# Mixer B of a streaming encoder: window-attention steps two in a turn, and late output projections by halves

## The chip, the cores and the metric

The kernel runs on the 8 NeuronCores of one Trainium2 chip. Each core takes one prompt stream of 2048 frames and one running stream of 64 new frames through the whole network; the cores exchange nothing. The time is device microseconds (us) of the slowest core, and the number compared is the median of several executions. In what follows PE is TensorE, DVE VectorE, ACT ScalarE, POOL GpSimd; PSUM has eight banks, numbered 0 to 7.

## What is computed

Four layers, each a token mixer and a squared-ReLU MLP, with an RMS norm ahead of each. Layers 0 and 2 use mixer A (differential attention), layers 1 and 3 mixer B, which is what the change touches. Cut to its core:

```python
def sink_attn_core(q, k, v, bias, mask, sink):          # mixer B
    s = einsum('bqngd,bknd->bngqk', q, k) * B_HD ** -0.5
    s = s + bias                                        # relative-position bias
    if mask is not None: s = where(mask, s, NEG)
    p = softmax(concatenate([s, sink], axis=-1))[..., :-1]
    return einsum('bngqk,bknd->bqngd', p, v)

def swa_prompt(h, w_qkv, sinks, w_o, table):
    q, k, v = swa_project(h, w_qkv)     # 16 query heads, 2 key/value heads, 64 wide
    ...                                 # chunks of 64: a query sees its own and the two before
    return o.reshape(B, S, 1024) @ w_o, k[:, S - WINDOW:], v[:, S - WINDOW:]

for i in range(4):
    x = x + mixer(rms_norm(x, g_mix[i]))
    x = x + square(relu(rms_norm(x, g_mlp[i]) @ w_up)) @ w_down
```

## The kernel before

**Tiling.** The 2112 tokens of a core are 17 tiles of 128 (the last has 64). The residual `X` and the transposed, normed activations `HT` stay in SBUF. Weights come through a ring of six slots by DMAs that POOL issues. The MLP works on tiles 0 to 7 and then 8 to 16.

**One list sets the order.** `build_order` writes one list of items for the whole program, and every engine walks through this list and issues its part of each item, in the list's order. Each engine is strictly in order, so an item's place in the list is its place on every engine that has a part in it. The planner keeps a clock `clk` of its own: `put(item, ns)` appends an item and moves this clock on; `later(ns, item)` makes an item due at a later clock, and it is appended behind the first `put` that carries the clock past that time; `need` and `need_if` append it at once.

**Mixer B** is written by `stage_B`. A step of `STEPS_B` is a pair of heads `u` (0 to 7) and a block `qq` of 256 queries. The order is: blocks 0 to 3 for every `u`, then blocks 4 to 8 for every `u`; block 8 is the 64 new frames of the running stream, a short step. That is 72 steps in a layer. The items of a step `n`:

- `bqk` (PE, L1088): scores into the two banks `2*(n%2)` and `2*(n%2)+1`, matmuls on array tiles of 64 rows (64*128 in the profile). It waits until ACT has read the scores of step n-2 out of these banks.
- `bexp`: ACT takes the exponential (L1338) into one of four buffers; DVE multiplies it by the bias (L1565; L1560 and L1562 for block 0; L1555 and L1557 for block 8).
- `bpv` (PE, L1110): values and row sums into bank `4 + n%2`, array tiles of 64 columns (128*64 in the profile). It waits for the bias multiply of its own step, and until DVE has read the result of step n-2 out of the bank.
- `bN`: ACT computes the reciprocal of the row sum as Exp(-Ln) (L1346, L1349), and DVE multiplies the values by it into `BOT` (L1572), which frees the bank of `bpv`.

**Fills** are the matmuls over the whole array (128*128) that the planner puts between these: `bQ` (a query projection, 8 matmuls of 512 columns, L1159, copied out by DVE, L1604), `bKV` (keys and values of a tile, 8 of 256 columns, L1123, keys copied by DVE, L1582, values by ACT, L1359), `bKT` (key transposes of two tiles, L1136 and L1587), `bO` (an output projection of a tile: two halves of 8 matmuls of 512, L1173, added to `X` by DVE, L1375). Behind an output projection come the norm for the MLP: `SQ` (ACT, L1275), `HN` (DVE, L1393), `NT` (transposes on PE, L1228, copied by DVE, L1400). All fills use banks 6 and 7 in turn (`banks_of`). The projections of tiles 8 to 16 can start only when the last `u` is done, so they stand at the end of the stage.

**A step before the change** is, in the list: scores of n+1, fills as far as `credit` goes, `bpv` of n-1, then in the next round `bexp` of n+1 and `bN` of n-1. So DVE's multiply for step n-2 stands in the list ahead of the fills of one whole further step before a `bpv` asks for its bank.

Of the kernel before, what the change touches and what calls it, by code (L numbers as in the profile page):

```python
# [18 lines left out]
NT = 17  # L19
# [6 lines left out]
TRAIL = 1  # L26
# [359 lines left out]
def stage_B(order, li):  # L386
    N = len(STEPS_B)
    fills = deque()
    lastu = {}

    def kv(t0, t1):
        for t in range(t0, t1):
            fills.append((("bKV", li, t), 8 * mm_ns(256)))
            if t % 2 == 1 or t == 16:
                fills.append((("bKT", li, t // 2), 4 * mm_ns(128)))

    def q(u, ch):
        fills.append((("bQ", li, u, ch), 8 * mm_ns(512 if ch < 4 else 64)))

    fills.append((("bCL", li), 0))  # L400
    kv(0, 2)
    q(0, 0)
    kv(2, 6)
    q(0, 1)
    kv(6, 8)
    turn = 0

    def norms_before(item):
# [6 lines left out]
    def blocked(item):  # L415
        return item[0] == "bO" and not lastu.get(min(item[2] // 2, 8), 10 ** 9) <= turn

    def give():
        item, ns = fills.popleft()
        norms_before(item)  # L420
        order.put(item, ns)
        if item[0] == "bO":
            order.normalise(("M", li, TG_OF[item[2]]), item[2])
        return ns

    def until(item):
        while item not in order.done:
            give()

    def wanted(n):  # L430
        u, qq, subs = STEPS_B[n]
        until(("bQ", li, u, min(qq // 2, 4)))
        for sub in subs:
            until(("bKC", li) if sub[2] == 17 else ("bKT", li, sub[2] // 2))

    order.put(("EB", li))
    wanted(0)
    order.put(("bqk", li, 0), 230)
    credit, rate = 0.0, 0.0
    late = []  # L440
    for n in range(N + TRAIL + 1):
        turn = n
        if n < N:
            u, qq, subs = STEPS_B[n]
            if n == 0 or STEPS_B[n - 1][0] != u:
                tg = 0 if qq < 4 else 1
                if tg == 0:
                    if u < 7:
                        q(u + 1, 0)
                        q(u + 1, 1)  # L450
                    else:
                        for ch in (2, 3, 4):
                            q(0, ch)
                        fills.append((("bKC", li), 2 * mm_ns(128)))
                    if u < 7:
                        kv(8 + u, 9 + u) if u < 6 else kv(14, 17)
                else:
                    fills.append((("bO", li, u), 16 * mm_ns(512)))
                    if u < 7:
                        for ch in (2, 3, 4):  # L460
                            q(u + 1, ch)
                    else:
                        for t in TG[1]:
                            fills.append((("bO", li, t), 16 * mm_ns(512)))
                total = sum(ns for it, ns in fills if it[0] != "bO" or it[2] < 8)
                rate, credit = total * 1.02 / (4 if tg == 0 else 5), 0.0
            order.put(("bexp", li, n))
        for x in [x for x in late if x[0] <= n]:
            late.remove(x)
            order.put(x[1])  # L470
            u, qq, _ = STEPS_B[x[1][2]]
            if u == 7:
                lastu[qq] = n + 1
        if n + 1 < N:
            wanted(n + 1)
            order.put(("bqk", li, n + 1), 230)
        if n < N:
            credit += rate
        while fills and credit > 0 and not blocked(fills[0][0]):
            credit -= give()  # L480
        if TRAIL <= n < N + TRAIL:
            order.put(("bpv", li, n - TRAIL), 430)
            late.append((n + 1, ("bN", li, n - TRAIL)))
    turn = 10 ** 9
    while fills:
        give()
# [81 lines left out]
def banks_of(items):  # L568
    out, n, up, dn, held = {}, 0, 0, 0, 0
    for it in items:  # L570
# [3 lines left out]
        elif kind in ("KC", "KT", "T", "bKV", "bKT", "bKC", "bQ", "NT"):  # L574
            keys = [it]
        elif kind in ("O", "bO"):
# [36 lines left out]
def _build(nc, es, known):  # L613
# [298 lines left out]
    def tensor_program():  # L912
# [156 lines left out]
        def window_tile(it):  # L1069
# [93 lines left out]
            elif kind == "bO":  # L1163
                t = it[2]
                R = rows(t)
                for k in range(4):
                    wait_ring(("bo", li, k))
                pe.wait_ge(v_fin.sem, v_fin[(li, "bN", STEP_OF_B[(7, min(t // 2, 8))])])
                for dh in range(2):
                    bank = BANK[it + (dh,)]  # L1170
                    take(bank)
                    for kk in range(8):
                        m = pe.matmul(PS[bank][0:R, :], BOT_ap(kk, t * 128, t * 128 + R), ring_o(("bo", li, kk // 2), kk % 2, dh),  # L1173
                                      start=(kk == 0), stop=(kk == 7))
                    m.then_inc(t_fill.sem, t_fill.up((li, "bO", t, dh)))
                    empties[bank] = (v_x, (li, "bO", t, dh))
# [193 lines left out]
    def vector_program():  # L1370
# [13 lines left out]
        for it in ORDER:  # L1384
# [161 lines left out]
            elif kind == "bexp":  # L1546
# [321 lines left out]
```

## Time and profile before

| | us |
|---|---|
| median of 3 runs | 3702.47 (3698.03 to 3703.01) |
| profiled execution | 3706.98 |
| its span on the slowest core (core 1) | 3705.9 |
| spans of all cores | 3685.8 to 3705.9 |
| stage B of layer 1, on core 1 | 1170.1 to 1413.5, 243.4 long |
| stage B of layer 3, on core 1 | 2987.2 to 3231.9, 244.7 long |

The profiled execution took 4.5 us more than the median. A stage B is counted from its first key/value matmul (L1123) to the first MLP matmul of its layer (L1190). Together they are 13% of the span. In a timeline row, the first number is the start in us from the span's start, the second how long the group lasted, and in brackets stands how long the engine was idle ahead of it and who ended this. Matmuls overlap, and their ends are modelled, so the distance between two starts is the better measure on PE.

### The profile page before, as it was taken

What the parts mean: (1) busy time and instruction counts of PE and PEld (TensorE: products, weight loads), DVE (VectorE), ACT (ScalarE), POOL (GpSimd) and SP (SyncE); (2) the same over time, 40 slices, a digit from 0 to 9 for tenths busy, and PEclk for the clock granted to TensorE, in tenths of its full rate; (3) what the DMA queues carried; (4) which work ended last, traced back from release to release, by engine and by line L of the source; (5) the groups of instructions that cost most, each with busy time, mean ns of one, the idle gap of its engine ahead of it and who ended that gap; (6) DMA issues with size and microseconds to landing.
All of it is one profiled execution on the core that took longest, in us unless ns stands there. A gap on an engine that the chain in (4) does not pass through costs nothing.

```text
span 3705.9 us, 76474 instructions; the slowest of 8 cores (3685.8 to 3705.9 us)
## 1 busy us (share of the span) xinstructions
PE 3435.0 (93%) x25628; PEld 1859.9 (50%) x25628; DVE 1908.6 (52%) x3636; ACT 1461.6 (39%) x2767; POOL 769.2 (21%) x1232
## 2 busy tenths in 40 slices
PE   5899898899999999999999898979999989999999
PEld 3665564444444554444456565644444445444444
DVE  5445557544435675454354545574454456643444
ACT  3555566222213762131236565652131247512222
POOL 2454453111111001010134454421101000001110
PEclk8999999999998999999999999999999989999999
DMA  7432331264635214554552332304454522256563
GB/s 149 65 59 43 57 60 31 29 86 55 89 49 67 38 19 55 82 81 57 83 70 57 54 62 48 63 13 64 60 82 56 82 36 32 26 83 85 99 91 83
DMA packets 354980, 231.54 MB, mean 62 GB/s; under 512 B 95114, under 2 KB 313204, under 8 KB 354612
## 3 DMA queue, kind: packets, MB, share of 16 engines
q0 software_dynamic: 275648, 173.24, 36.5%
q1 hardware_dynamic: 78964, 53.42, 4.7%
q8 instruction: 229, 3.75, 0.4%
q14 instruction: 139, 1.14, 0.1%
HBM read 356.17 MB, written 43.78 MB: 108 GB/s over the span
## 4 chain that ended last, share of the span: by engine, by line
PE 81%; DVE 7%; issue 6%; ACT 4%; DMA 1%; POOL 1%; DVEq 0%; ACTq 0%; SPq 0%; POOLq 0%
PE ps L1212 25%; PE ps L1190 22%; PE ps L1026 6%; PE ps L981 6%; PE ps L951 4%; PE ps L1173 3%; PE ps L998 3%; PE ps L1064 3%; DVE X L1375 2%; PE ps L1159 2%; PE ps L1228 1%; PE ps L1110 1%; DVE ARENA L1393 1%; DMA RING<-mlp_w_down 1%; ACT ARENA L1275 1%
## 5 line engine op out<-in xcount | busy, mean ns | idle before, releaser
L1212 PE MATMUL ps<-RING,ARENA 128*128 128x512 bf16 (+1 forms) x4352 | 952.7, 379 | 1.5 <-DMA RING<-mlp_w_down 1.5
L1190 PE MATMUL ps<-HT,RING 128*128 128x512 bf16 (+1 forms) x5120 | 931.2, 343 | 4.2 <-ACT ARENA L1366 2.7
L1375 DVE TENSOR_TENSOR X<-ps,X 128x512 f32<-128x512 f32 (+1 forms) x884 | 595.3, 688 | 582.6 <-PE ps L1212 482.3
L1366 ACT ACTIVATE ARENA<-ps 128x512 f32<-128x512 f32 (+1 forms) x640 | 321.0, 522 | 1337.8 <-PE ps L1190 1331.9
L1190 PEld LDWEIGHTS ps<-HT,RING 128*128 128x128 bf16 x5120 | 431.6, 98 | 491.5 <-issue 26.6
L1212 PEld LDWEIGHTS ps<-RING,ARENA 128*128 128x128 bf16 (+1 forms) x4352 | 424.9, 99 | 503.2 <-issue 8.6
L1309 ACT ACTIVATE ARENA<-ps 128x768 bf16<-128x768 f32 (+2 forms) x688 | 563.0, 867 | 262.5 <-PE ps L951 258.9
L1621 DVE TENSOR_TENSOR ARENA<-ARENA 128x512 bf16<-128x512 f32 (+1 forms) x640 | 372.6, 598 | 566.8 <-ACT ARENA L1366 566.8
L1641 POOL DMA_DIRECT2D RING<-mlp_w_up x128 | 112.7, 883 | 1372.1 <-PE ps L1212 747.2
L981 PE MATMUL ps<-ARENA 128*128 128x129 bf16 (+1 forms) x4640 | 331.3, 221 | 4.3 <-DVE ARENA L1477 2.3
L981 PEld LDWEIGHTS ps<-ARENA 128*128 128x128 bf16 (+1 forms) x4640 | 289.9, 98 | 55.2 <-issue 20.7
L1026 PE MATMUL ps<-RING,HT 128*128 128x256 bf16 (+1 forms) x2176 | 279.0, 275 | 23.9 <-DVE ARENA L1523 9.9
L1026 PEld LDWEIGHTS ps<-RING,HT 128*128 128x128 bf16 (+1 forms) x2176 | 198.9, 99 | 81.2 <-issue 58.2
L1275 ACT ACTIVATE ARENA<-X 128x1024 bf16<-128x1024 f32 (+1 forms) x153 | 161.2, 1054 | 193.7 <-DVE X L1375 175.3
L951 PE MATMUL ps<-ARENA 64*128 64x256 bf16 (+4 forms) x2208 | 206.0, 275 | 18.9 <-ACT ARENA L1309 11.9
L1523 DVE COPY ARENA<-ps 128x512 f32<-128x512 f32 x144 | 95.2, 661 | 215.6 <-PE ps L1026 189.5
L1064 PE MATMUL ps<-RING,ARENA 128*128 128x512 bf16 (+1 forms) x544 | 153.0, 382 | 47.0 <-DVE X L1375 33.7
L1400 DVE TENSOR_TENSOR HT<-ps,gT 128x1024 bf16<-128x1024 bf16 (+1 forms) x136 | 161.3, 1187 | 31.3 <-PE ps L1228 30.7
L1646 POOL DMA_DIRECT2D RING<-mlp_w_down x128 | 91.9, 724 | 371.1 <-PE ps L1190 321.7
L998 PE MATMUL ps<-HT,RING 128*128 128x512 bf16 (+1 forms) x640 | 138.9, 351 | 18.3 <-DVE ARENA L1523 12.5
L1477 DVE TENSOR_TENSOR ARENA<-ARENA,E 128x256 bf16<-128x256 bf16 (+3 forms) x368 | 137.2, 403 | 34.7 <-ACT ARENA L1309 34.3
L1159 PE MATMUL ps<-HT,RING 128*128 128x512 bf16 (+1 forms) x640 | 135.8, 357 | 6.4 <-DVE ARENA L1604 4.0
(109 smaller groups left out, 2807.4 us busy)
## 6 DMA issues: line engine op xcount, KB each, us to landing
RING<-mlp_w_up POOLq DMA_DIRECT2D x128, 512.0 KB, 10.0
RING<-mlp_w_down POOLq DMA_DIRECT2D x128, 512.0 KB, 16.1
a_k_prompt<-ARENA SPq DMA_DIRECT2D x128, 128.0 KB, 1.9
a_v_prompt<-ARENA SPq DMA_DIRECT2D x128, 128.0 KB, 2.0
RING<-a_w_qkv POOLq DMA_DIRECT2D x48, 256.0 KB, 7.3
RING<-b_w_qkv POOLq DMA_DIRECT2D x18, 512.0 KB, 6.4
X<-x_prompt SPq DMA_DIRECT2D x16, 512.0 KB, 19.7
y_prompt<-ARENA SPq DMA_DIRECT2D x16, 512.0 KB, 2.6
```

What stands on the lines that cost most here:

```text
L951: m = pe.matmul(PS[b0 + s][0:nk, coff:coff + c1 - c0], KT_ap(p, 64 * s, 64 * s + 64, kcol, kcol + nk), QT_ap(p, 64 * s, 64 * s + 64, c0, c ...
L981: m = pe.matmul(PS[4 + s][0:nq, qi * 129:qi * 129 + 129], PTA_ap(n % 4, nk, off, off + nq)[:, s, :], V_ap(p, 0, nk, vt, 0, 129), start=(fi ...
L998: m = pe.matmul(PS[bank][:, 0:g1 - g0], ring_w(w, 128)[:, c, :], hT_ap(c, g0, g1), start=(c == 0), stop=(c == 7))
L1026: m = pe.matmul(PS[bank][0:R, i * 256:i * 256 + 256], hT_ap(c, t * 128, t * 128 + R), ring_w(w, 256)[:, c, :], start=(c == 0), stop=(c == 7))
L1064: m = pe.matmul(PS[bank][0:R, :], OT_ap((2 * pair + kk) % 3, t * 128, t * 128 + R), ring_o(w, kk, dh), start=(kk == 0), stop=(kk == 1))
L1159: m = pe.matmul(PS[bank][:, 0:g1 - g0], ring_w(w, 256)[:, c, (u % 2) * 128:(u % 2) * 128 + 128], hT_ap(c, g0, g1), start=(c == 0), stop=(c ...
L1190: m = pe.matmul(PS[bank][:, 0:m1 - m0], ring_w(w, 256)[:, c, (fcc % 2) * 128:(fcc % 2) * 128 + 128], hT_ap(c, m0, m1), start=(c == 0), sto ...
L1212: m = pe.matmul(PS[bank][0:R, :], AT_ap(fcc, lc, lc + R), ring_o(w, fcc % 2, dh), start=(fcc == 0), stop=(fcc == 7))
L1309: e = act.activation(out=PTA_ap(n % 4, nk, c0, c1), in_=PS2(b0, nk, c0, c1), func=AF.Exp, scale=0.125)
L1366: act.activation(out=rel_ap(relus % 3, m1 - m0), in_=PS[BANK[it]][:, 0:m1 - m0], func=AF.Relu).then_inc(a_relu.sem, a_relu.up(it[1:]))
L1375: return dve.tensor_tensor(X[0:R, t, dh * 512:dh * 512 + 512], PS[bank][0:R, :], X[0:R, t, dh * 512:dh * 512 + 512], ALU.add)
L1621: dve.tensor_tensor(AT_ap(fcc, m0 - c0, m1 - c0), rel, rel, ALU.mult).then_inc(v_act.sem, v_act.up(it[1:]))
```

## The change

`StageB` takes the place of the helpers inside `stage_B`, and a **turn** (`TURNS_B`) that of a step: blocks (0,1), (2,3), (4,5) and (6,7) of a pair of heads make a turn of two steps, and block 8 is a turn alone. There are 40 turns in a layer. A turn is, in the list: `bexp` of its steps, a `slot` for a small item (key transposes, and with them the end of the query projection queue is handled), fills, another `slot`, `bpv` of the steps of the turn before, their `bN`, the scores of the next turn. The bias multiply of DVE is now an item of its own (`bE`), due 1200 and 2200 ns of the planner's clock behind the `bexp`, and so is DVE's multiply by the reciprocal (`bM`), due 1000 and 1700 behind `bN`; ahead of a `bpv` only `need_if` brings them in. Output projections are given by halves. In `banks_of`, the halves of tiles 8 to 16 take banks 2, 3, 4, 5 in turn, which scores and values no longer need by then; the others stay in 6 and 7.

```diff
+TURNS_B = turns_of_B()
+class StageB:
...
+    def out(self, t):
+        for dh in range(2):
+            self.big.append((("bO", self.li, t, dh), 8 * mm_ns(512)))
...
+    def scores(self, turn):
+        for i, n in enumerate(turn):
+            self.order.put(("bqk", self.li, n), 0 if i + 1 < len(turn) else 150 + 220 * len(turn))
...
+            for i, n in enumerate(turn):
+                order.put(("bexp", li, n))
+                order.later(1200 + 1000 * i, ("bE", li, n))
+            credit += rate * (len(turn) if qq < 8 else 0.5)
+        prev = TURNS_B[k - 1] if k else []
+        st.slot()
+        while credit > 0:
+            ns = st.give()
+            if ns is None:
+                break
+            credit -= ns
+        st.slot()
+        for n in prev:
+            order.need_if(("bE", li, n))
+            order.need_if(("bM", li, n - 2))
+            order.put(("bpv", li, n), 480)
+        for i, n in enumerate(prev):
+            order.put(("bN", li, n))
+            order.later(1000 + 700 * i, ("bM", li, n))
...
-        elif kind in ("KC", "KT", "T", "bKV", "bKT", "bKC", "bQ", "NT"):
+        elif kind == "bO" and it[2] >= 8:
+            out[it] = (2, 3, 4, 5)[tail % 4]
+            tail += 1
+            continue
+        elif kind in ("KC", "KT", "T", "bKV", "bKT", "bKC", "bQ", "bO", "NT"):
```

What the engines then issue is shown at three places. In the changed kernel the lines are L1672 for the copy of a query projection, L1640 for the multiply by the reciprocal, L1633 for the bias multiply (L1623 and L1625 for block 8, L1628 and L1630 for block 0), L1650 for the key copy, L1443 for the add to `X`, L1461 for `HN`, L1241 for the output projection and L1296 for `NT`.

**DVE, blocks 0 to 3 of layer 1.** Before, some steps from the middle of this part; a multiply by the reciprocal is L1572:

```order
L1572 TENSOR_TENSOR ARENA<-ps,ARENA 128x256
L1604 CAST ARENA<-ps 128x512
L1565 TENSOR_TENSOR ARENA<-ARENA,E 128x1024
L1572 TENSOR_TENSOR ARENA<-ps,ARENA 128x256
L1604 CAST ARENA<-ps 128x512
L1565 TENSOR_TENSOR ARENA<-ARENA,E 128x1024
```

Now, at the same place:

```order
L1633 TENSOR_TENSOR ARENA<-ARENA,E 128x1024
L1672 CAST ARENA<-ps 128x512
L1640 TENSOR_TENSOR ARENA<-ps,ARENA 128x256 x2
L1633 TENSOR_TENSOR ARENA<-ARENA,E 128x1024 x2
L1672 CAST ARENA<-ps 128x512
L1640 TENSOR_TENSOR ARENA<-ps,ARENA 128x256 x2
L1628 TENSOR_TENSOR ARENA<-ARENA,E 128x2x256
L1630 TENSOR_TENSOR ARENA<-ARENA,E 128x2x128
L1650 CAST ARENA<-ps 128x256
L1633 TENSOR_TENSOR ARENA<-ARENA,E 128x1024
```

The two multiplies that free the banks of the next two `bpv` now stand together, directly behind the copy of the query projection given in the same turn; before, each stood ahead of a copy that a later `bpv` had time for.

**DVE, the turn of block 8** (here that of `u` = 3, blocks 4 to 8). Before:

```order
L1604 CAST ARENA<-ps 128x512
L1400 TENSOR_TENSOR HT<-ps,gT 128x8x128
L1555 TENSOR_TENSOR ARENA<-ARENA,E 128x2x64
L1557 TENSOR_TENSOR ARENA<-ARENA,E 64x2x64
L1572 TENSOR_TENSOR ARENA<-ps,ARENA 128x256
L1604 CAST ARENA<-ps 128x64
L1565 TENSOR_TENSOR ARENA<-ARENA,E 128x1024
L1572 TENSOR_TENSOR ARENA<-ps,ARENA 128x256
```

Now:

```order
L1672 CAST ARENA<-ps 128x64
L1461 TENSOR_SCALAR ARENA<-X,stats 128x1024
L1640 TENSOR_TENSOR ARENA<-ps,ARENA 128x256
L1623 TENSOR_TENSOR ARENA<-ARENA,E 128x2x64
L1625 TENSOR_TENSOR ARENA<-ARENA,E 64x2x64
...
```

Behind these, one more L1640 follows, then the copy of the norm's transposes. PE has no fill in this turn: between the scores of block 8 and the next scores it has two `bpv` and nothing else, and these want the results of the two `bpv` issued just ahead.

**PE, the end of the stage.** Before, tiles 8 to 16 in pieces of 16 matmuls in banks 6 and 7 with the transposes:

```order
L1173 MATMUL ps<-RING,ARENA 128x512 x32
L1228 MATMUL ps<-ident,ARENA 128x128 x8
L1173 MATMUL ps<-RING,ARENA 128x512 x16
L1228 MATMUL ps<-ident,ARENA 128x128 x8
L1173 MATMUL ps<-RING,ARENA 128x512 x16
```

Now, with all `bpv` of the stage ahead of them, in banks 2 to 5:

```order
L1241 MATMUL ps<-RING,ARENA 128x512 x8
L1296 MATMUL ps<-ident,ARENA 128x128 x8
L1241 MATMUL ps<-RING,ARENA 128x512 x32
L1296 MATMUL ps<-ident,ARENA 128x128 x8
L1241 MATMUL ps<-RING,ARENA 128x512 x16
```

The work is the same; one tile's projection (tile 8) no longer stands between the last `bpv`, and the transposes have moved by half a tile.

## Rows read from the trace of the kernel before

**Rows 1.** The page: busy time of each engine, and one costly group

```profile
PE 3435.0 (93%) x25628; PEld 1859.9 (50%) x25628; DVE 1908.6 (52%) x3636; ACT 1461.6 (39%) x2767; POOL 769.2 (21%) x1232
...
L1375 DVE TENSOR_TENSOR X<-ps,X 128x512 f32<-128x512 f32 (+1 forms) x884 | 595.3, 688 | 582.6 <-PE ps L1212 482.3
```

**Rows 2.** Busy time by stretch: both stages B, then the first one's start

```profile
core 1: us, PE busy (x) PEld busy (x) DVE busy (x) ACT busy (x) POOL busy (x), PEclk, DMA share, GB/s
1170.10:1413.50 243.40, 220.74 (x2104) 123.10 (x2102) 156.89 (x297) 147.00 (x311) 13.65 (x18) 0.95 0.23 31
2987.20:3231.90 244.70, 220.67 (x2104) 122.75 (x2102) 156.79 (x297) 146.87 (x311) 13.66 (x18) 0.95 0.22 31
1170.10:1207.20 37.10, 27.68 (x204) 15.78 (x202) 16.50 (x30) 8.97 (x21) 7.11 (x10) 0.77 0.53 65
```

**Rows 3.** Waits of PE, 1170.0 to 1413.5: total us, times, longest

```profile
PE ps L1136 <- DVE ARENA L1582: 4.7, 5, 2.1
PE ps L1173 <- DVE X L1375: 3.0, 6, 0.5
PE ps L1228 <- DVE ARENA L1393: 2.4, 1, 2.4
...
PE ps L1088 <- ACT ARENA L1338: 2.1, 4, 0.8
PE ps L1159 <- DVE ARENA L1604: 1.6, 6, 0.5
...
PE ps L1110 <- DVE ARENA L1572: 0.8, 1, 0.8
```

**Rows 4.** Timeline of PE in blocks 0 to 3

```profile
1215.82 0.40 PE L1088 MATMUL ps<-ARENA 64*128 64x256 bf16 x6 [0.43 <-ACT ARENA L1338]
...
1217.98 0.30 PE L1110 MATMUL ps<-ARENA 128*64 128x256 bf16 x2
...
1218.55 0.40 PE L1088 MATMUL ps<-ARENA 64*128 64x256 bf16 x6
1218.87 1.90 PE L1159 MATMUL ps<-HT,RING 128*128 128x512 bf16 x8
1220.70 0.30 PE L1110 MATMUL ps<-ARENA 128*64 128x256 bf16 x2
```

**Rows 5.** Timeline of PE: a query projection and the scores that wait for it

```profile
1193.06 1.89 PE L1159 MATMUL ps<-HT,RING 128*128 128x512 bf16 x8
1195.99 0.40 PE L1088 MATMUL ps<-ARENA 64*128 64x256 bf16 x6 [1.05 <-DVE ARENA L1604]
```

**Rows 6.** Timeline of DVE: a copy, a bias multiply, a reciprocal multiply

```profile
1195.05 0.69 DVE L1604 CAST ARENA<-ps 128x512 bf16<-128x512 f32 x1 [1.32 <-PE ps L1159]
1195.66 0.68 DVE L1565 TENSOR_TENSOR ARENA<-ARENA,E 128x1024 bf16<-128x1024 bf16 x1
...
1216.44 0.43 DVE L1572 TENSOR_TENSOR ARENA<-ps,ARENA 128x256 bf16<-128x256 f32 x1 [0.18 <-ACT ARENA L1349]
```

**Rows 7.** Timeline of PE: the scores behind the values of one step

```profile
1297.65 0.40 PE L1088 MATMUL ps<-ARENA 64*128 64x256 bf16 x6
```

**Rows 8.** Timeline of ACT: exponentials of block 8, Ln and Exp, next exponential

```profile
1296.90 0.26 ACT L1334 ACTIVATE ARENA<-ps 128x128 bf16<-128x128 f32 x1
1297.06 0.26 ACT L1335 ACTIVATE ARENA<-ps 64x128 bf16<-64x128 f32 x1
1297.83 0.48 ACT L1346 ACTIVATE ARENA<-ps,esk 128x256 f32<-128x256 f32 x1 [0.51 <-PE ps L1110]
1298.39 0.42 ACT L1349 ACTIVATE ARENA<-ARENA 128x256 f32<-128x256 f32 x1
1298.72 1.01 ACT L1338 ACTIVATE ARENA<-ps 128x1024 bf16<-128x1024 f32 x1
```

**Rows 9.** Timeline of PE at the two stages' ends

```profile
1378.01 7.73 PE L1173 MATMUL ps<-RING,ARENA 128*128 128x512 bf16 x32
...
3197.09 7.08 PE L1173 MATMUL ps<-RING,ARENA 128*128 128x512 bf16 x32
```

More of the change, by code:

```diff
@@ L413, in norms_before @@
                 order.need(("NT", ("N", li), t))
[L415 to L420, printed above, removed]
         order.put(item, ns)
-        if item[0] == "bO":
+        self.at[item] = order.clk
+        if item[0] == "bO" and item[3] == 1:
             order.normalise(("M", li, TG_OF[item[2]]), item[2])
-        return ns
-    def until(item):
-        while item not in order.done:
-            give()
@@ L430, in wanted, with sort_head @@
[L430 to L434, printed above, removed]
+    def sort_head(self):
+        while self.big and (self.big[0][0][0] in ("bKT", "bKC") or self.big[0][0][0] == "bQ" and self.big[0][0][3] == 4):
+            item, ns = self.big.popleft()
+            at = self.at.get(("bKV", self.li, min(2 * item[2] + 1, 16)), 0) + 1500 if item[0] == "bKT" else 0
+            self.small.append((at, item, ns))
@@ new lines, in blocked, with give, slot @@
+    def blocked(self):
+        item = self.big[0][0]
+        return item[0] == "bO" and not self.ready.get(min(item[2] // 2, 8), 1e18) <= self.order.clk
+    def give(self):
+        self.sort_head()
+        if not self.big or self.blocked():
+            return None
+        item, ns = self.big.popleft()
+        self.put(item, ns)
+        self.sort_head()
+        return ns
+    def slot(self):
+        self.sort_head()
+        for i, (at, item, ns) in enumerate(self.small):
+            if at <= self.order.clk:
+                self.small.pop(i)
+                self.put(item, ns)
+                return
@@ new lines, in until, with wanted @@
+    def until(self, item):
+        while item not in self.order.done:
+            self.sort_head()
+            if any(x[1] == item for x in self.small):
+                while item not in self.order.done:
+                    _, it, ns = self.small.pop(0)
+                    self.put(it, ns)
+            else:
+                self.give()
+    def wanted(self, turn):
+        for n in turn:
+            u, qq, subs = STEPS_B[n]
+            self.until(("bQ", self.li, u, min(qq // 2, 4)))
+            for sub in subs:
+                self.until(("bKC", self.li) if sub[2] == 17 else ("bKT", self.li, sub[2] // 2))
@@ L441, in stage_B @@
[L441 to L447, printed above, removed]
+    K = len(TURNS_B)
+    for k in range(K + 1):
+        if k < K:
+            turn = TURNS_B[k]
+            u, qq, _ = STEPS_B[turn[0]]
+            if qq in (0, 4):
+                if qq == 0:
                     if u < 7:
-                        q(u + 1, 0)
-                        q(u + 1, 1)
+                        st.q(u + 1, 0)
+                        st.kv(8 + u, 9 + u) if u < 6 else st.kv(14, 17)
+                        st.q(u + 1, 1)
@@ L459, in stage_B @@
                     if u < 7:
[L460 to L461 removed]
+                        st.q(u + 1, 3)
+                        st.q(u + 1, 4)
                     else:
                         for t in TG[1]:
[L464 to L466 removed]
@@ L467, in stage_B @@
[L467 to L483, printed above, removed]
@@ L484, in stage_B @@
-    turn = 10 ** 9
-    while fills:
-        give()
+                            st.out(t)
+                total = sum(ns for it, ns in st.big if it[0] != "bO" or it[2] < 8)
+                rate, credit = total * 1.02 / (4 if qq == 0 else 4.5), 0.0
+            for i, n in enumerate(turn):
[3 more added lines that the diff above has]
+        prev = TURNS_B[k - 1] if k else []
@@ L489, in stage_end @@
+        if k + 1 < K:
+            st.wanted(TURNS_B[k + 1])
+            st.scores(TURNS_B[k + 1])
+    for n in range(len(STEPS_B) - 4, len(STEPS_B)):
+        order.need_if(("bM", li, n))
+    while st.big:
+        if st.give() is None:
+            order.clk += 300
 def stage_end(order):
@@ L568, in banks_of @@
 def banks_of(items):
-    out, n, up, dn, held = {}, 0, 0, 0, 0
+    out, n, up, dn, held, tail = {}, 0, 0, 0, 0, 0
     for it in items:
@@ L1545, in vector_program @@
                     v_x.now[("O", li, t)] = v_x.n
[L1546 removed]
+            elif kind == "bE":
                 _, li, n = it
```

102 lines of the change are left out of this document (58 added, 44 removed).

## Prediction

> **What bounds the kernel now.** The page comes first: PE is busy 93% of the span and no other engine more than 52% [rows 1], so the time is PE's own work and the gaps in it. The change touches only the two stages B. The view by stretches says how long they are and how full: 243.4 and 244.7 us, PE busy 220.7 in each, at a mean granted clock of 0.95 [rows 2]. What is left, 22.7 us in the first, is gaps, and the list of PE's waits says whose: the six kinds that matter here make 14.6, and only two of them hold a wait of over 2 us [rows 3]. Most stand at the start, for key copies and projections, and at the end. ACT is busy 147 of 243 us and DVE 157 [rows 2]: both have room on average, so what counts is the order in which they serve PE.
>
> **What PE pays at a change of tile shape.** This is what pairing removes. The timeline has scores at 1218.55, a projection at 1218.87, values at 1220.70 [rows 4]. The projection is 8 x 512 columns, 1.71 us at 2.4 GHz, and the next group starts 1.83 behind it: 0.12 more. The scores are 512 column times (pairs run side by side), 0.21, and the next starts 0.32 behind: 0.11 more. The values are 1024 column times, 0.43, and take 0.57, from 1217.98 to 1218.55: 0.14 more. So each step over from one of the three shapes (128*128, 64*128, 128*64) to another costs 0.11 to 0.14; I take 0.12, the middle. By the order of the two programs there are 203 such steps in a stage B before and 112 now. 91 x 0.12 = **10.9 us gained in a layer** (10.0 to 12.7).
>
> The Trainium skill (TensorE: Matmul & The Clock Gate, "Step-by-step: what each phase is for") has a drain of about 128 cycles behind the last column, which back-to-back matmuls hide; were that all that a change of shape costs, it would be 0.05 us at 2.4 GHz and the term 4.9 us, an estimate from that page. The rows show twice as much, and the sum does not use it.
>
> **What else is gained.** (a) The start, 1170.1 to 1207.2, holds 27.7 us of busy PE in 37.1 at a clock of 0.77 [rows 2]. The new list brings the projection ahead of the key transposes and gives four tiles of keys and values with a projection in one run, so that several of the waits for DVE's copies (that of 1.05 is one [rows 5]) have other work ahead of them. Followed to the same projection, the start comes out 4.5 us shorter, of which 0.5 is changes of shape: 4.0 (2 to 6). (b) In blocks 0 to 3 three of the four waits for the exponential (0.43 and alike, together 1.3 [rows 3, 4]), the long one of 2.1 for a key copy [rows 3] and small ones go, since transposes now stand with the other fills: 4.6. (c) In blocks 4 to 8 the waits of the short projection for its bank, 1.6 in six times [rows 3]: 1.5. (d) At the end: six waits of 0.5 for the add into `X` [rows 3] go with four banks, since an add takes 0.69 [rows 1] and now has two further halves of PE's time. The 2.4 for `HN` and the 0.8 for a bank of values [rows 3] are gone from their places. 6.2. Sum of (a) to (d): 16.3, and with the shapes **27.2 us a layer**.
>
> **What is new: the bank of the values.** A `bpv` needs the bank of two steps ago, so with pairs the multiply of the turn before must be done. Before, nothing waited there but once, 0.8 [rows 3]. Now the two multiplies stand on DVE directly behind the copy of the turn's projection (the first order fence), and DVE is in order: `bpv` waits for the projection's last matmul, its copy, and the multiply. The nearest row has the same chain without the multiply: a projection starts at 1193.06, would be over at 1194.89, and the scores waiting for the copy start at 1195.99, 1.10 later [rows 5]. The copy holds DVE 0.61 (1195.05 to 1195.66) and the multiply runs 0.43 [rows 6] in place of the copy's 0.69 end: 1.10 - 0.69 + 0.61 + 0.43 = 1.43 to 1.45.
> - Five turns of blocks 0 to 3 have only one projection as their last fill: 5 x 1.43 = 7.2.
> - Five have a projection and then a key/value tile (8 x 256 columns, 0.85), which covers part: 5 x 0.58 = 2.9.
> - At the passage to block 4 three turns have little or badly placed cover (transposes of the cache alone; two bias multiplies between): 0.8 + 1.7 + 1.9 = 4.4.
>
> **The turn of block 8** has no fill. From the end of a `bpv` to the `bpv` that takes its bank: Ln starts 0.18 behind the end (1297.65 to 1297.83 [rows 7, 8]), Exp 0.56 later and runs 0.42, the multiply starts about 0.10 later (a copy starts at 1195.05, 0.10 behind its matmuls' end, 1193.06 + 1.89 [rows 5, 6]) and runs 0.43, and PE starts 0.25 after a copy's end (1195.74 to 1195.99 [rows 5, 6]). That is 1.94. PE has in that time the second `bpv` 0.43, the short scores 0.17 and two changes 0.24: 0.84. So the first wait is 1.1, or 1.2 with ACT just coming from a square. For the second, ACT takes 0.89 for one Ln and Exp (1297.83 to 1298.72), then the two short exponentials, which end 0.42 behind their start (1296.90 to 1297.32), and DVE must do their bias multiplies ahead of the multiply that PE wants: about 1.1 again. 2.3 a turn, seven times: 16.1. From below, the second wait could vanish in the first one's shadow: 1.2 a turn. The last two turns (block 8 of the last `u` with nothing at all behind it, an ACT square ahead of its Ln): 0.8 + 3.7 = 4.5.
>
> Together 7.2 + 2.9 + 4.4 + 16.1 + 4.5 = **35.1 us lost a layer**. Below: 1.10 in place of 1.43, nothing for the covered five, 1.2 for block 8, half of the rest: 5.5 + 8.4 + 4.5 = 18.4. Above: every wait 20% longer, 42.
>
> **The clock.** It fell to its lower level behind such gaps: at the end of layer 1, after PE waited 2.4 us, 32 matmuls took 7.73 against 7.08 at the same place of layer 3, where it had not fallen [rows 9]. That is 0.65 for the tail of one fall, and I take 1.5 for a whole one. The start shows it at 0.77 [rows 2]. I count two more falls in a layer, 3 us; none to twelve are possible. The Trainium skill (TensorE: Matmul & The Clock Gate, "What's actually happening") says that the granted clock follows how busy PE has been; the trace agrees, and this speaks against the change.
>
> **Sum.** 27.2 gained, 35.1 + 3 lost: 10.9 lost a layer, 21.8 in both. The profiled execution took 3707.0, so the changed kernel would take 3728.8 there, and 3724 against the median of 3702.5. DMAs: output-projection and MLP weights are released a few us earlier or later by the order; none of PE's waits in stage B is for a DMA [rows 3], and the order leaves their place relative to the fills as it was, so nothing is counted.
>
> **Rivals.**
> 1. *The pairing wins.* Waits at their lower bound and shapes at the upper: 12.7 + 16.3 - 18.4 = 10.6 gained a layer, 21 in all: 3681. The mechanism is that ACT and DVE run ahead in the turns with two fills, so that a multiply is done by the time PE asks. For it: both have a third of their time free. Against it: DVE's place behind the copy is fixed by the list, and no lead helps. It decides from where the new waits of a layer sum to less than 27. Chance 0.17.
> 2. *Even.* The new waits are about a quarter shorter than worked out, and eat just what the shapes, the start and the four banks give: 3703. Chance 0.15.
> 3. *The clock.* Every turn of block 8 and every uncovered wait costs a fall: 12 a layer at 1.5 us, 18, in place of 3: 7.9 + 18 = 25.9 a layer, 52 in all: 3754. For it: the falls at the start and end of stage B stand behind waits like these. Against it: layer 3 had the same 2.4 us wait at its end without a fall. Chance 0.13.
> 4. That the change doesn't do what it says is ruled out by the order: 91 fewer changes of shape, late halves in four banks.
>
> **The numbers.** The forecast, 3724, has 0.55. The range 3696 to 3760 takes in "even" and the clock's case and leaves out most of the first rival. A measurement of this kernel can tell about 0.2%, 7.4 us, from no change. Faster by more has the first rival's 0.17, within it 0.15, slower 0.68.
>
> **What would show it.** In the profile after, each stage B should be near 254 us instead of 244. PE's waits should have a new head, L1178 (values) for DVE L1640 with some 30 us a stage, in three sizes: about 1.4 and 0.6 in blocks 0 to 3, and pairs near 1.1 around block 8. The waits of 0.50 at the end should be gone; between paired scores, and between paired values, no 0.12. The forecast is wrong if L1640 ends less than 25 us of waits in a stage, if the mean granted clock of the stage is below 0.9, or if something in the MLP or mixer A stages, whose order is the same, moves.

## The result, and the profile after

The changed kernel takes 3710.64 us (median). Against the kernel before on the same chip the ratio is **1.0022, 95% interval 1.0013 to 1.0031**: 8 us slower, at the edge of what can be told from no change. The forecast was 3724 in a range of 3696 to 3760: the side is right, the loss 2.7 times too large. (In some executions one die runs at a lower clock; every ratio here leaves these out, while the medians in us include them and lie up to 2.3 us higher for it.)

The page of the changed kernel, beside [rows 1]:

```profile
PE 3414.8 (92%) x25628; PEld 1862.1 (50%) x25628; DVE 1898.4 (51%) x3636; ACT 1466.8 (40%) x2767; POOL 770.2 (21%) x1232
```

PE is busy 20 us less and the span is 1.4 longer: more of it is gaps. Where they are is told by the view by stretches (both stages B, the first one's start as far as the fifth query projection, the last turns of the first stage; core 7), beside [rows 2]:

```profile
core 7: us, PE busy (x) PEld busy (x) DVE busy (x) ACT busy (x) POOL busy (x), PEclk, DMA share, GB/s
1165.57:1414.90 249.33, 213.84 (x2103) 124.14 (x2101) 153.16 (x297) 148.41 (x311) 13.66 (x18) 0.97 0.22 30
2983.39:3234.27 250.88, 213.39 (x2103) 124.49 (x2101) 153.18 (x297) 148.54 (x311) 13.66 (x18) 0.97 0.22 30
1165.57:1194.27 28.70, 22.98 (x192) 13.74 (x189) 15.68 (x29) 8.21 (x19) 7.11 (x10) 0.94 0.63 78
1362.00:1388.17 26.17, 22.17 (x188) 11.93 (x189) 13.80 (x27) 14.00 (x32) 0.00 (x0) 0.87 0.15 20
```

Both stages are longer, 249.3 and 250.9 on this core for 243.4 and 244.7. The start is shorter, 28.7 for 37.1, at a granted clock of 0.94 for 0.77. The waits of PE from 1160 to 1420 (total, times, longest) have the head that was foreseen:

```profile
PE ps L1178 <- DVE ARENA L1640: 27.4, 31, 1.6
PE ps L1204 <- ACT ARENA L1427: 1.8, 3, 1.1
PE ps L1296 <- ACT ARENA L1427: 1.3, 1, 1.3
```

In place of [rows 4 to 6], first a turn of blocks 0 to 3 whose last fill is a projection (timeline, PE and DVE), then PE in the values of the next turn, which has a key/value tile behind its projection:

```profile
1199.28 1.89 PE L1227 MATMUL ps<-HT,RING 128*128 128x512 bf16 x8
...
1201.28 0.69 DVE L1672 CAST ARENA<-ps 128x512 bf16<-128x512 f32 x1 [1.30 <-PE ps L1227]
1201.88 0.75 DVE L1640 TENSOR_TENSOR ARENA<-ps,ARENA 128x256 bf16<-128x256 f32 x2
1202.44 0.30 PE L1178 MATMUL ps<-ARENA 128*64 128x256 bf16 x2 [1.27 <-DVE ARENA L1640]
...
1207.08 0.30 PE L1178 MATMUL ps<-ARENA 128*64 128x256 bf16 x2 [0.40 <-DVE ARENA L1640]
...
1207.53 0.30 PE L1178 MATMUL ps<-ARENA 128*64 128x256 bf16 x2
```

This is the chain of the prediction: the copy holds DVE 0.60, PE starts 0.56 behind it, with the first of the two multiplies between, and that is 3.16 behind the projection's start; without the wait it would be 1.83. That is 1.33 where 1.43 was worked out. The last two rows are the values of two paired steps: they start 0.45 apart, where the values of a single step took 0.57, so the 0.12 between them is gone as foreseen.

In place of [rows 7, 8], a turn of block 8 (ACT, DVE, PE):

```profile
1291.33 0.48 ACT L1414 ACTIVATE ARENA<-ps,esk 128x256 f32<-128x256 f32 x1
...
1291.61 0.35 PE L1156 MATMUL ps<-ARENA 64*128 64x64 bf16 x4
...
1292.31 0.75 DVE L1461 TENSOR_SCALAR ARENA<-X,stats 128x1024 bf16<-128x1024 f32 x1
1292.78 0.42 ACT L1417 ACTIVATE ARENA<-ARENA 128x256 f32<-128x256 f32 x1
1292.98 0.41 DVE L1640 TENSOR_TENSOR ARENA<-ps,ARENA 128x256 bf16<-128x256 f32 x1
...
1293.10 0.26 ACT L1402 ACTIVATE ARENA<-ps 128x128 bf16<-128x128 f32 x1
...
1293.54 0.30 PE L1178 MATMUL ps<-ARENA 128*64 128x256 bf16 x2 [1.58 <-DVE ARENA L1640]
...
1293.62 0.23 DVE L1623 TENSOR_TENSOR ARENA<-ARENA,E 128x128 bf16<-128x128 bf16 x1 [0.22 <-ACT ARENA L1403]
...
1293.90 0.41 DVE L1640 TENSOR_TENSOR ARENA<-ps,ARENA 128x256 bf16<-128x256 f32 x1
...
1294.45 0.30 PE L1178 MATMUL ps<-ARENA 128*64 128x256 bf16 x2 [0.27 <-DVE ARENA L1640]
```

A normalisation of 0.75 (L1461) stands on DVE ahead of the first multiply, so the first wait is longer than the 1.2 foreseen. The second is short: ACT has both Ln and Exp behind it at 1293.20, ahead of the short exponentials of block 8 (L1402), and the second multiply, held up by block 8's bias multiplies (L1623), begins 0.36 behind PE's restart. By PE's starts the two cost more than the list has. From 1291.61 to 1293.54 are 1.93, where the short scores take 0.28 with their change of shape: 1.65. From 1293.54 to 1294.45 are 0.91, where two paired values stand 0.45 to 0.47 apart: 0.44.

In place of [rows 9], the end of the first stage (PE):

```profile
1370.64 0.30 PE L1178 MATMUL ps<-ARENA 128*64 128x256 bf16 x2 [0.51 <-DVE ARENA L1640]
1372.18 0.30 PE L1178 MATMUL ps<-ARENA 128*64 128x256 bf16 x2 [0.61 <-DVE ARENA L1640]
1373.62 0.30 PE L1178 MATMUL ps<-ARENA 128*64 128x256 bf16 x2 [0.80 <-DVE ARENA L1640]
1375.86 0.27 PE L1178 MATMUL ps<-ARENA 128*64 128x64 bf16 x2 [1.61 <-DVE ARENA L1640]
1376.36 3.60 PE L1241 MATMUL ps<-RING,ARENA 128*128 128x512 bf16 x8
...
1380.60 7.58 PE L1241 MATMUL ps<-RING,ARENA 128*128 128x512 bf16 x32
```

Four waits, and behind them eight matmuls in 3.60 where eight take 1.90: the engine is at 1.2 GHz. The granted clock of this stretch is 0.87.

To see each part over all cores, I cut each stage B at PE's own groups: first key/value matmul, fifth projection Q(2,0), fifteenth Q(7,0), Q(1,3), Q(7,3), first MLP matmul. Starts are read from the timelines of the eight cores; the table has the mean over cores and both layers. The last columns are the whole stage and the measured ratio (its interval stands with each experiment). The list also moves work over three of the cuts: a group of values (0.6) leaves the start, and the third and the last stretch trade fills. How far a start varies by itself is seen in e7: its order there is that of the kernel before, and it is 0.8 shorter.

| kernel | start | five `u`, blocks 0-3 | passage | six `u`, blocks 4-8 | end | stage B | ratio |
|---|---|---|---|---|---|---|---|
| before | 35.8 | 43.5 | 31.2 | 75.8 | 55.6 | 241.9 | 1 |
| changed | 27.8 | 47.6 | 30.3 | 83.2 | 58.5 | 247.4 | 1.0022 |
| multiply first (e1) | 28.0 | 41.0 | 29.1 | 80.2 | 58.2 | 236.6 | 0.9953 |
| single steps in 0-3 (e5) | 28.9 | 53.2 | 33.0 | 83.0 | 58.5 | 256.5 | 1.0065 |
| late halves in two banks (e4) | 27.8 | 47.6 | 30.0 | 82.8 | 61.5 | 249.8 | 1.0033 |
| before, four banks (e7) | 35.0 | 43.5 | 31.1 | 75.8 | 51.7 | 237.1 | 0.9968 |
| e1 + fill at 8 (e2) | 28.0 | 41.0 | 30.4 | 76.0 | 56.9 | 232.3 | 0.9933 |
| before, new start (e6) | 30.5 | 43.5 | 30.3 | 75.8 | 55.5 | 235.6 | 0.9963 |
| e1 with single steps in 0-3 (e8) | 28.1 | 44.4 | 28.2 | 80.2 | 59.0 | 239.9 | 0.9987 |
| e2 + last turns (e9) | 27.9 | 41.0 | 28.6 | 76.2 | 49.8 | 223.5 | 0.9893 |
| e9 + transposes later (e10) | 27.8 | 41.0 | 28.7 | 74.0 | 49.8 | 221.4 | 0.9876 |

So the change gained 8.0 at the start and 0.9 in the passage, and lost 4.1, 7.4 and 2.9 elsewhere: 5.5 a layer, 11 in both, where the times say 8. Stretches are compared and not spans, because the profiled execution of the kernel before spent 1573 us between its two stages and the others 1567 to 1572 (the changed one 1570), in the same order of work; these 3 us are the difference between 11 and 8.

### The profile page after: what moved, and what is told of

Read it like the earlier page. It is cut to its first block, busy times and chain, and to the rows that moved or that the text cites. A ratio compares the mean times of both kernels' runs of the same rounds, so it can differ in the third digit from the quotient of the medians.

```text
span 3707.3 us, 76474 instructions; the slowest of 8 cores (3691.9 to 3707.3 us)
## 1 busy us (share of the span) xinstructions
PE 3414.8 (92%) x25628; PEld 1862.1 (50%) x25628; DVE 1898.4 (51%) x3636; ACT 1466.8 (40%) x2767; POOL 770.2 (21%) x1232
## 4 chain that ended last, share of the span: by engine, by line
PE 81%; DVE 7%; issue 6%; ACT 5%; POOL 1%; DMA 1%; DVEq 0%; ACTq 0%; SPq 0%; POOLq 0%
PE ps L1280 25%; PE ps L1258 23%; PE ps L1094 6%; PE ps L1049 6%; PE ps L1019 4%; PE ps L1241 3%; PE ps L1066 3%; PE ps L1132 2%; DVE X L1443 2%; PE ps L1227 2%; PE ps L1296 2%; ACT ARENA L1343 1%; DVE ARENA L1461 1%; PE ps L1178 1%; ACT ARENA L1377 1%
## 5 line engine op out<-in xcount | busy, mean ns | idle before, releaser
L1258 PE MATMUL ps<-HT,RING 128*128 128x512 bf16 (+1 forms) x5120 | 927.5, 343 | 2.9 <-DMA RING<-mlp_w_up 2.2
L1443 DVE TENSOR_TENSOR X<-ps,X 128x512 f32<-128x512 f32 (+1 forms) x884 | 595.0, 688 | 584.8 <-PE ps L1280 481.8
L1066 PE MATMUL ps<-HT,RING 128*128 128x512 bf16 (+1 forms) x640 | 138.8, 351 | 18.4 <-DVE ARENA L1591 12.5
L1386 ACT COPY ARENA<-ps 128x774 f32<-128x774 f32 (+2 forms) x112 | 76.4, 682 | 155.2 <-PE ps L1049 154.8
```

Source lines behind the costliest of these rows:

```text
L1066: m = pe.matmul(PS[bank][:, 0:g1 - g0], ring_w(w, 128)[:, c, :], hT_ap(c, g0, g1), start=(c == 0), stop=(c == 7))
L1258: m = pe.matmul(PS[bank][:, 0:m1 - m0], ring_w(w, 256)[:, c, (fcc % 2) * 128:(fcc % 2) * 128 + 128], hT_ap(c, m0, m1), start=(c == 0), sto ...
L1443: return dve.tensor_tensor(X[0:R, t, dh * 512:dh * 512 + 512], PS[bank][0:R, :], X[0:R, t, dh * 512:dh * 512 + 512], ALU.add)
```

## The experiments

**The place of the multiply (e1).** My theory: the loss is DVE's order, not the pairing. The changed kernel, with the multiply on DVE's list right behind the turn's values instead of behind the next fill's copy:

```diff
-            order.later(1000 + 700 * i, ("bM", li, n))
+            order.later(200 + 100 * i, ("bM", li, n))
```

> The changed kernel with one number pair altered: the multiply by the reciprocal (bM) is due 200 and 300 ns behind bN instead of 1000 and 1700, so that on DVE it stands ahead of the copy of the turn's query projection and no longer behind it. Theory A (the multiply's place behind the copy makes PE wait): the waits of 1.27 and 0.40 us of values for L1640 in blocks 0 to 3 vanish, 5 x 1.27 + 5 x 0.40 + 1.27 at block 4 = about 10 us a layer, those of the turns of block 8 (1.86 each) stay; L1640 makes PE wait some 17 us in a stage instead of 27.4; the time is 17 to 20 us below the changed kernel, about 0.9970 of the kernel before. Theory B (the reciprocal itself comes late from ACT once two steps share a turn, and DVE's order does not matter): waits and time as in the changed kernel, 1.002.

Measured: 3685.45 us, ratio 0.9953 (0.9938 to 0.9967), 25 us below the changed kernel. The waits for the multiply from 1160 to 1420, and the same turn of blocks 0 to 3, whose last fill is a projection (one of its eight matmuls has no record):

```profile
PE ps L1178 <- DVE ARENA L1640: 10.9, 17, 1.2
```

```profile
1196.29 1.67 PE L1227 MATMUL ps<-HT,RING 128*128 128x512 bf16 x7
1196.49 0.42 DVE L1640 TENSOR_TENSOR ARENA<-ps,ARENA 128x256 bf16<-128x256 f32 x1 [0.74 <-ACT ARENA L1417]
...
1197.36 0.42 DVE L1640 TENSOR_TENSOR ARENA<-ps,ARENA 128x256 bf16<-128x256 f32 x1 [0.45 <-ACT ARENA L1417]
...
1197.90 0.30 PE L1178 MATMUL ps<-ARENA 128*64 128x256 bf16 x2
...
1198.08 0.69 DVE L1672 CAST ARENA<-ps 128x512 bf16<-128x512 f32 x1
```

The multiplies run while DVE has nothing else (0.74 and 0.45 idle ahead of them) and the copy stands behind them; the values at 1197.90 wait for nothing. Waits of 0.3 to 0.6 for the exponential take a small part back (2.4 in six). The gain is more than the 17 to 20 us of theory A, because the turn of block 8, which was to stay as it was, got shorter too: its first multiply no longer stands behind the normalisation, and it waits 1.03 + 0.24 for 1.58 + 0.27. One pair of numbers in the list is worth more than the whole change cost: 10.8 a layer. The stage is 5.3 below the kernel before, so with this list the whole change wins, as rival 1 had it. Not everywhere: the start is 7.8 shorter than before, and the six `u` of blocks 4 to 8 are still 4.4 longer.

**Single steps in blocks 0 to 3 (e5), and the same with DVE's order mended (e8).** e5 undoes the pairing where a turn's only cover is one or two fills:

```diff
-        if ... and STEPS_B[i][1] % 2 == 0 and STEPS_B[i][1] < 8:
+        if ... and STEPS_B[i][1] % 2 == 0 and 4 <= STEPS_B[i][1] < 8:
```

> The changed kernel with turns of one step in blocks 0 to 3 and of two only from block 4 on. Theory A (in blocks 0 to 3 a turn of two costs more in waits than its fewer changes of tile shape give): four steps come down from 9.55 us to about 8.3, some 6 us a layer, the L1640 waits of this part are gone, about 0.999 of the kernel before. Theory B (fewer changes of shape are worth more than the waits there): the part becomes longer by about 0.7 us per four steps, 5 us a layer, 1.005 of the kernel before.

Measured: 3725.96 us, ratio 1.0065 (1.0051 to 1.008): slower than the changed kernel, not faster. DVE and PE in a single turn, and two of PE's waits from 1160 to 1420:

```profile
1205.94 0.69 DVE L1672 CAST ARENA<-ps 128x512 bf16<-128x512 f32 x1 [2.42 <-PE ps L1227]
1206.54 0.68 DVE L1633 TENSOR_TENSOR ARENA<-ARENA,E 128x1024 bf16<-128x1024 bf16 x1
1207.14 0.42 DVE L1640 TENSOR_TENSOR ARENA<-ps,ARENA 128x256 bf16<-128x256 f32 x1
...
1207.57 0.30 PE L1178 MATMUL ps<-ARENA 128*64 128x256 bf16 x2 [1.74 <-DVE ARENA L1640]
```

```profile
PE ps L1178 <- DVE ARENA L1640: 18.2, 19, 1.7
PE ps L1178 <- DVE ARENA L1633: 16.0, 13, 1.8
```

DVE stood idle for 2.42, then had the copy, the bias multiply and the multiply in a row, with PE waiting for the last. The edit had taken away the pairing and left the late bias multiply and multiply, which a single step has less work to hide. So e5 could not tell the two apart, and e8 does: single steps, both put early.

```diff
-                order.later(1200 + 1000 * i, ("bE", li, n))
+                order.later(1200 + 1000 * i if qq >= 4 else 0, ("bE", li, n))
...
-            order.later(1000 + 700 * i, ("bM", li, n))
+            order.later(200 + 100 * i, ("bM", li, n))
```

> The run with single steps in blocks 0 to 3 (3726), with VectorE's list as the kernel before had it there: the bias multiply ahead of the fill's copy, the last multiply right behind its values. Against the run with pairs and the multiply first (3685.5) it differs only by the pairing of blocks 0 to 3. Theory A (single steps were slow because of what stands on VectorE): four steps take about 8.6 us as in the kernel before, against 8.2 with pairs, so 8 x 0.4 us a layer more than 3685.5: 3692, ratio 0.997. Theory B (in this list a single step costs by itself, one turn in four having no fill): 3715 or more, ratio above 1.003.

Measured: 3692.66 us, ratio 0.9987 (0.997 to 1.0004); stage B 239.9. Theory A held: 16.6 us a layer of e5 are DVE's order. What pairing blocks 0 to 3 is worth, with the waits that hang on it, is the difference to e1, 3.3 us a layer (3.2 expected).

**Banks of the late halves (e4, e7).** e4 gives the changed kernel its two fill banks back at the end; e7 (the second diff) gives the kernel before four banks there.

```diff
-        elif kind == "bO" and it[2] >= 8:
-            out[it] = (2, 3, 4, 5)[tail % 4]
-            tail += 1
-            continue
```

```diff
+        elif kind == "bO" and it[2] >= 9:
+            for dh in range(2):
+                out[it + (dh,)] = (2, 3, 4, 5)[tail % 4]
+                tail += 1
+            continue
```

> The changed kernel with the late output projections back in banks 6 and 7, halves and all else as changed. Theory A (four banks take away the waits of 0.50 for the add into X): six or seven waits of about 0.5 us come back in each stage, 3 to 3.5 us a layer, about 1.004 of the kernel before. Theory B (halves alone do it): no such waits, 1.002 as the changed kernel.

> The kernel before with only this: output projections of tiles 9 to 16 take banks 2, 3, 4, 5 in turn, still both halves in one item. Theory A: the six waits of 0.50 in each stage vanish, 3 us a layer, 6 in all, 0.9984 of the kernel before. Theory B (DVE's adds, norms and copies are what the end is paced by): the waits move to another bank or to the norm, 1.000.

Measured: e4 3715.73, ratio 1.0033 (1.0021 to 1.0046); e7 3691.54, ratio 0.9968 (0.9955 to 0.9982). By these times alone e4 and the changed kernel are not apart, as the intervals overlap. A late tile in the kernel before, in e7, and in the changed kernel (PE):

```profile
1386.68 3.61 PE L1173 MATMUL ps<-RING,ARENA 128*128 128x512 bf16 x16 [0.50 <-DVE X L1375]
...
1391.24 3.61 PE L1173 MATMUL ps<-RING,ARENA 128*128 128x512 bf16 x16 [0.50 <-DVE X L1375]
```

```profile
1383.77 0.61 PE L1233 MATMUL ps<-ident,ARENA 128*128 128x128 bf16 x8
1384.22 3.62 PE L1178 MATMUL ps<-RING,ARENA 128*128 128x512 bf16 x16
1387.67 0.61 PE L1233 MATMUL ps<-ident,ARENA 128*128 128x128 bf16 x8
```

```profile
1392.21 0.61 PE L1296 MATMUL ps<-ident,ARENA 128*128 128x128 bf16 x8
1392.66 3.62 PE L1241 MATMUL ps<-RING,ARENA 128*128 128x512 bf16 x16
1396.26 0.61 PE L1296 MATMUL ps<-ident,ARENA 128*128 128x128 bf16 x8
```

A tile took 4.56 in the kernel before and takes 3.90 in e7: 0.66 saved where the list of waits had 0.50. Between transposes and matmuls of one shape the next group starts 0.16 ahead of the modelled end of the last, and a wait costs that overlap too. That is why e7 gains 3.9 in the end stretch and not 3. In the changed kernel a tile takes 4.05: its transposes come 3.60 behind the projection's start instead of 3.45. There the normalisation ends on DVE 0.25 ahead of them (it starts at 1391.22 and takes 0.74), so they wait 0.15, too short for the list. The four banks are worth 3.0 to the changed kernel in the end stretch (61.5 to 58.5).

**The start (e6).** The kernel before, with only the first fills in another order: the transposes of tiles 0 and 1 behind the first projection, those of tiles 4 and 5 behind the second one and two more tiles:

```diff
     kv(0, 2)
+    fills.pop()
     q(0, 0)
+    fills.append((("bKT", li, 0), 4 * mm_ns(128)))
     kv(2, 6)
+    fills.pop()
     q(0, 1)
     kv(6, 8)
+    fills.insert(len(fills) - 1, (("bKT", li, 2), 4 * mm_ns(128)))
```

> The kernel before, single steps and all, with only the start of stage B reordered: the first projection ahead of the first key transposes, the second one ahead of keys and values 6 and 7. Tells what of the start's gain is the order's. The prediction put the start at 4.5 us a layer with the changed list. Theory A (the waits for the copies lose their place, and the low clock at the start, 13 to 20 us long in most cores before, gets as short as in the changed kernel, 3.4 us or none): 5 us a layer, 3692, ratio 0.9973. Theory B (the start's waits are set by VectorE's and ScalarE's copies, whatever the order, and only the clock of that run was lower by chance): 3701, ratio 0.9995.

Measured: 3690.42 us, ratio 0.9963 (0.9943 to 0.9983). The start is 5.3 shorter and the passage 0.9: theory A, which had 5 us a layer. In the first 25 us of the first stage B (1165 to 1190) the granted clock was 0.66 to 0.86 on the eight cores of the kernel before; in e6 it is 1.00 on seven of them and 0.86 on the last. In e7, whose start has the order of the kernel before, it is 0.73 to 0.90. The order of the first fills alone lifts the clock there, so that gain was no accident, and it makes up most of the changed kernel's gain at the start. The rest (30.5 to 27.8, of which 0.6 is the moved group of values) comes with the rest of the list, the pairs and the key/value runs; no run takes these apart.

**A fill for the turn of block 8 (e2).** e1, and the credit of the last three turns of each `u` dealt 2.0, 1.0, 1.5 instead of 2, 2, 0.5, which moves `Q(u+1, 3)` with its short one into the turn of block 8:

```diff
-            credit += rate * (len(turn) if qq < 8 else 0.5)
+            credit += rate * (2.0, 1.0, 1.5)[qq // 2 - 2] if qq >= 4 else rate * len(turn)
```

> The changed kernel with the multiply handed to VectorE right behind the turn (as in the run that took 3685.5) and, besides, the projection Q(u+1, 3) with its short one moved from the turn of blocks 6 and 7 into the turn of block 8, which had no fill. In that run the turn of block 8 still waits 1.03 + 0.24 us for the multiplies, seven times a layer in two layers, 17.8 us. Theory A (these waits stand only because nothing covers them): they go, the turn that gave its fill away keeps a half of an output projection (1.75 us) in front of its first values and waits at most 0.2: 3669, ratio to the kernel before 0.991. Theory B (the fill is only moved, and the turn that loses it waits as long for its own multiplies or exponentials): 3685, ratio 0.9955.

Measured: 3674.52 us, ratio 0.9933 (0.9918 to 0.9947). It gains 8 us on e1 by the stretches (4.3 a layer) where A said 16; by the times alone the two are not apart, as the intervals overlap. Both of the turn's waits for the multiply are gone, and another stands in their place (list of waits from 1150 to 1425, then one turn of block 8, DVE and PE):

```profile
PE ps L1296 <- DVE ARENA L1461: 7.4, 9, 1.7
...
PE ps L1178 <- DVE ARENA L1640: 2.1, 3, 1.2
```

```profile
1294.13 0.75 DVE L1461 TENSOR_SCALAR ARENA<-X,stats 128x1024 bf16<-128x1024 f32 x1 [0.26 <-ACT stats L1350]
...
1295.13 0.61 PE L1296 MATMUL ps<-ident,ARENA 128*128 128x128 bf16 x8 [0.67 <-DVE ARENA L1461]
```

The transposes of the normalised tile now wait 0.67 in each of these turns for the normalisation. DVE is not what holds it up: it stood idle for 0.26 until ACT had the tile's statistics (L1350). Six `u` take 76.0 for 80.2: 0.7 each, not 1.27.

**The last turns (e9).** e2, and the two halves of tile 8 may stand between the last four groups of values, in the fill banks; an output projection counts as ready 2.2 us earlier, which also fills one empty turn of the passage.

```diff
+        if k == K:
+            credit = 1.0
+            for n in TURNS_B[-2] + TURNS_B[-1]:
+                order.need_if(("bE", li, n))
+                order.need_if(("bM", li, n))
...
-                st.ready[STEPS_B[n][1]] = order.clk + 2500
+                st.ready[STEPS_B[n][1]] = order.clk + 300
...
-        elif kind == "bO" and it[2] >= 8:
+        elif kind == "bO" and it[2] >= 9:
```

> The first run of this set, with the last turns covered too: the two halves of the output projection of tile 8 go between the last four groups of values (in the two banks of the fills) in place of behind them. In the run at 3685.5 these turns wait 1.18 + 2.56 us, and the transposes behind them 1.71. Theory A: 1.0 + 2.0 + 1.2 of it go in each layer, and the clock keeps its upper level over the first late tiles: 8 us below the first run of this set, 3661, ratio 0.989. Theory B (the half only moves the wait, since the values of step 67 must be multiplied before it can start): as the first run of this set.

> The run with a fill in the turn of block 8 and the last turns covered, once more, since that one left two undisturbed times of 3657.7 and 3659.8 and no interval. Expected 3658 where the kernel before takes 3699 to 3702, ratio 0.989; if its gain over the run without the covered last turns (0.9933) was an accident of the clock, 0.993.

Measured: the profiled execution of the first run took 3657.73; the repeat has 3660.48, ratio 0.9893 (0.9876 to 0.991). The end goes from 56.9 to 49.8, more than the 4.2 of waits in theory A: the granted clock from 1350 to 1415 is 1.00 on all eight cores, where e2 has 0.92 to 0.97. With the waits went the fall.

**The transposes behind the fill (e10).** e9, the transposes of tiles 0 to 7 due 1.2 us later:

```diff
-            self.later(4800, ("NT", ph, t), 8 * mm_ns(128))
+            self.later(4800 if ph[0] != "M" or t >= 8 or ph[1] % 2 == 0 else 6000, ("NT", ph, t), 8 * mm_ns(128))
```

> The kernel of the next run of this set, with one thing more: in stage B the transposes of a normalised tile of the first eight stand behind the turn's projection in place of ahead of it. In the run of that kernel that took 3657.7 the transposes wait 0.7 us for the normalisation, eight times in the first stage B, 5.8 us. Theory A (VectorE ends the normalisation 0.7 us late and nothing else waits behind it): these waits go, 5 us a layer: 3648, ratio 0.9865. Theory B (the copy of the projection stands behind on VectorE and its reader waits in turn): as the next run.

Measured: 3655.18 us, ratio 0.9876 (0.9859 to 0.9892), the fastest of all. Six `u` take 74.0 for 76.2, so 2.2 of the 5 us a layer: as theory B had it, the next reader waits in turn (1160 to 1420, L1677 is the copy of the projection):

```profile
PE ps L1246 <- DVE ARENA L1677: 3.0, 6, 0.5
```

Against e9 the times alone are not apart: the intervals overlap.

## Why the prediction was right in its side and wrong in its size

- **The bank of the values**: right as a mechanism; e1 moves the multiply alone and gets 10.8 a layer back. The sum of 35.1 was worked out between PE's starts, so it is held against starts: 1.33 for 1.43 in five turns; 0.47 for 0.58 in five; 1.65 + 0.44 for 2.3 in each turn of block 8 (about 14.7 for 16.1); 4.1 for 4.5 in the last turns; 2.7 for 4.4 in the passage. That is some 30.5 in the first stage, 4.5 less than forecast. The list of waits has 27.4 for the same, as it leaves out up to 0.2 of each. **Block 8 was right by offset errors**: its second wait was taken as "about 1.1 again", with the two short exponentials ahead of the second Ln and Exp, and they came behind (0.44; the floor, "could vanish in the first one's shadow", was nearer); its first was 1.2 and became 1.65, because the normalisation stood ahead on DVE. The passage is the term that was most too large.
- **The start**: "4.5 us shorter, of which 0.5 is changes of shape"; 7.4 measured, without the moved group of values. It was followed at a full clock. The prediction had the 0.77 in view and left it out of this term.
- **The clock**: "I count two more falls in a layer" failed as one number for two places. At the start the low stretch went (0.77 to 0.94 over the rows above; e6). At the end it got longer behind the last turns' waits (0.87; eight matmuls in 3.60): from 3165 to 3230, at the end of layer 3, the granted clock was 1.00 on seven cores of the kernel before and 0.97 on the last, and is 0.92 to 0.95 on the eight of the changed one. Over cores and layers the low level costs some 2.4 us a layer more there, an estimate from the mean granted clock of the end stretch (0.94 for 0.98), near the 3 of the forecast. e9 shows what covering the waits was worth. The Trainium skill (TensorE: Matmul & The Clock Gate, "What's actually happening") has the granted clock follow how busy PE has been: the trace agrees at both places, and the rule cuts both ways, for an order that closes gaps as for one that opens them.
- **The four banks**: "six waits of 0.5" were 0.66 each (e7), and 0.15 a tile came back as a wait for the normalisation. In the changed kernel the net is the 3.0 foreseen.
- **Changes of shape**: not measured alone over a stage. PE's timelines have 203 before and 112 after, as counted from the order, and paired values stand 0.45 apart for 0.57. e1 against e8 gives pairing in blocks 0 to 3 with all that hangs on it, 3.3 a layer; the 42 changes of shape between them (154 in e8, 112 in e1) would be 5.0 at 0.12 each.
- **What else is gained, (b)**: "the long one of 2.1 for a key copy" did not go whole. In its place the same transposes wait 1.1 for ACT's copy of the values (L1204 for L1427 in the list of waits).
- **The sum**: 10.9 lost a layer forecast, 5.5 in the stretches. The start is 2.9 better than forecast and the waits for the bank 4.5, so some 2 are worse elsewhere: 1.0 is the 0.15 of seven late tiles and 1.1 the wait for the copy of the values. Smaller differences, those of the clock among them, I have not traced to rows.
- **Rivals**: "against it: DVE's place behind the copy is fixed by the list" is true and is the point. Rival 1 lost by one pair of numbers in the planner's list, not by the idea of pairs. Rival 2, "even", at 3703, is nearer to the 3710.6 than the forecast of 3724: its condition, waits a quarter shorter, was half met (30.5 for 35.1), and the start gave the rest. Rival 3's falls did not come: the stage's mean clock rose from 0.95 to 0.97.
- **The marks set in advance**: L1178 for L1640 has 27.4 us, above the 25 below which the forecast was to fall; the stage on core 7 is 249 to 251 and not 254; the 0.50 waits are gone; between the two stages the other kernels spend 1567 to 1572 us, none more than the kernel before.

## What to carry to other kernels

When a pool of two buffers is used in pairs, put the work that frees a buffer on its engine ahead of the next fill's copy; an in-order engine that idles 2.4 us and then does three things while the bottleneck waits is the sign. Cover the turns that have no fill before judging a new grouping: here order, cover and banks were worth 26 us a layer (247.4 to 221.4), the pairing 3.3 in the blocks where it was isolated. No run takes single steps in blocks 4 to 8 with the mended list, so what the pairs are worth there stays open. And an experiment that undoes a grouping must undo the list that was tuned for it too, or it measures the list.

## What the runs showed of the chip that I had not expected

- A wait in the list understates its cost where groups of one shape follow each other: 0.50 listed, 0.66 a tile returned (4.56 to 3.90 us); 0.27 listed, 0.44 by the starts, between two paired values.
- The order of the first fills at a stage's start lifts the granted clock of the first 25 us from 0.66-0.86 to 1.00 on seven of eight cores (e6), and covering the waits of 1.2 to 2.6 us at its end lifts it from 0.92-0.97 to 1.00 on all eight (e9).
- A wait that is removed returns less than its length where the next one in line is close behind: 0.7 of 1.27 us in e2, 2.2 of 5.8 in e10; and more than its length where the clock comes back with it (e9: 8.8 a layer for 4.2 of waits, part of it the filled turn of the passage).
